# Feed-forward up products by a seven-product block scheme in 20 of 22 pairs of a two-layer decoder trunk

### What does this kernel compute?

```python
def conv_ffn(xn, conv_prev, lp):
    h = xn @ lp['ffn_w_up']                      # (tokens, 1024) @ (1024, 2 * 2816)
    u, v = h[..., :D_FF], h[..., D_FF:]
    u_full = jnp.concatenate([conv_prev.astype(u.dtype), u], axis=1)
    u_c = causal_dwconv(u_full, lp['ffn_conv_w'], lp['ffn_conv_b'])   # width 3
    y = (jax.nn.silu(u_c) * v) @ lp['ffn_w_down']
    return y, u_full[:, -(FFN_CONV - 1):]
```

### What does the change do?

Pairs 0 and 1 stay as they were. For pairs 2 to 21, the token columns are cut into two halves of 160, the 1024 features into two halves of four blocks, and u and v are the two column blocks of the output. Seven block products (four 128x128 by 160-column matmuls each) replace eight. Their operands are sums: four of the tokens, made once in a layer after the tokens have been multiplied by `rsx`, and four of the weights (128x512 each), made for every pair on VectorE one pair ahead. The seven results are combined by additions on VectorE, with three PSUM copies on ScalarE and one addition on GpSimd. The first convolution step moves from VectorE to ScalarE, and VectorE forms the hidden tile of pair j - 1 before it takes pair j out of PSUM. The cores of the diff:

```diff
+            def seven_up(l, j):
+                i = j - PLAIN
+                w = wsum[i % 2]
+                def product(p, held, moving):
+                    out = banks.open("seven", "p", l, j, p)
+                    pe.wait_ge(*banks.before("p", l, j, p))
+                    for k in range(4):
+                        last = mm(out[:, 0:HALF], held[:, k, :], moving[:, k, :], start=(k == 0), stop=(k == 3))
+                    last.then_inc(banks.full("p", l, j, p), 1)
+                u = slot("fu", j, "block", l, i, 7).rearrange("p (k c) -> p k c", k=KD)
+                if i == 0:
+                    pe.wait_ge(*on["xs_ready"].at(l, 2))
+                product(1, u[:, 0:4, :], xq[0][0])
+                if i == 0:
+                    pe.wait_ge(*on["t_up"].at(l, 4))
+                pe.wait_ge(*on["w_sum"].at(l, 4 * i + 2))
+                product(6, w[1], tsum[1])
+                product(5, w[0], tsum[0])
+                pe.wait_ge(*on["w_sum"].at(l, 4 * i + 3))
+                product(3, w[3], xq[1][1])
+                product(2, u[:, 4:8, :], xq[1][0])
+                pe.wait_ge(*on["w_sum"].at(l, 4 * i + 4))
+                product(7, w[2], tsum[2])
+                v = slot("fv", j, "block", l, i, 4).rearrange("p (k c) -> p k c", k=KD)
+                product(4, v[:, 4:8, :], tsum[3])
...
+            def weight_sums(l, i, which=(0, 1, 3, 2)):
+                n, ((u0, u1, u_here), (v0, v1, v_here)) = block_weights(l, i)
+                w = [v[:, 0:n, :] for v in wsum[i % 2]]
+                if which[0] == 0:
+                    dve.wait_ge(*u_here)
+                    dve.wait_ge(*v_here)
+                    if i >= 2:
+                        dve.wait_ge(*block_used(l, i - 2))
+                for k in which:
+                    a, b, op = ((v0, v1, ALU.add), (w[0], u0, ALU.subtract), (u0, v0, ALU.subtract),
+                                (u1, w[1], ALU.subtract))[k]
+                    if k in (1, 3):
+                        dve.wait_ge(on["w_sum"].sem, on["w_sum"].n)
+                    TTO(w[k], a, b, op).then_inc(V.fire(on["w_sum"]), 1)
...
+            def up_conv(l, j):
+                u, c = ubuf[j % 2], uc[j % 2][:, 0:UCONV]
+                dve.wait_ge(*on["c_first"].at(l, j + 1))
+                STT(c, u[:, 1:1 + UCONV], pc(l, "fc_w", NFF + j), c, ALU.mult, ALU.add).then_inc(V.step(), 1)
+                dve.wait_ge(*V.last)
+                STT(c, u[:, 2:2 + UCONV], pc(l, "fc_w", 2 * NFF + j), c, ALU.mult, ALU.add).then_inc(V.fire(on["uc_ready"]), 1)
+            def hidden(l, j):
+                full, v = ue[j % 2], vr[j % 2]
+                e, c = full[:, 0:UCONV], uc[j % 2][:, 0:UCONV]
+                dve.wait_ge(*on["u_sigmoid"].at(l, j + 1))
+                TTO(e, e, c, ALU.mult).then_inc(V.step(), 1)
+                dve.wait_ge(*V.last)
+                if j >= PLAIN:
+                    dve.wait_ge(*on["v_sum"].at(l, j - PLAIN + 1))
+                TTO(hff[:, j, 0:TP], e[:, 0:TP], v[:, 0:TP], ALU.mult).then_inc(V.step(), 1)
+                TTO(bview(hff[:, j, TP:T]), new_of(full), bview(v[:, TP:T]), ALU.mult).then_inc(V.fire(on["h_ready"]), 1)
+            def token_sums(l):
+                for f in range(2):
+                    TTO(xs[:, 4 * f:4 * f + 4, :], xg[:, 4 * f:4 * f + 4, :], spread(rsx[:, :], 1, 4),
+                        ALU.mult).then_inc(V.fire(on["xs_ready"]), 1)
+                sums(tsum, xq, on["t_up"])
+            def up_first(l, j):
+                b = banks.of("p", l, j, 2)
+                dve.wait_ge(*banks.filled("p", l, j, 2))
+                TTO(ubuf[j % 2][:, 2:2 + HALF], b[:, 0:HALF], prod_a[j % 2], ALU.add).then_inc(V.free("p", l, j, 2), 1)
+            def up_second(l, j):
+                u, n = ubuf[j % 2], TP - HALF
+                b = banks.of("p", l, j, 6)
+                dve.wait_ge(*V.last)
+                dve.wait_ge(*banks.filled("p", l, j, 6))
+                dve.wait_ge(*banks.emptied("p", l, j, 1))
+                TTO(sum_u2, b[:, 0:HALF], prod_a[j % 2], ALU.add).then_inc(V.free("p", l, j, 6), 1)
+                dve.wait_ge(*V.last)
+                dve.wait_ge(*banks.emptied("p", l, j, 5))
+                TTO(sum_u4, sum_u2, prod_df[j % 2][:, 1, :], ALU.add).then_inc(V.step(), 1)
+                dve.wait_ge(*V.last)
+                dve.wait_ge(*on["u_saved"].at(l, j - 1))
+                b = banks.of("p", l, j, 3)
+                dve.wait_ge(*banks.filled("p", l, j, 3))
+                TTO(u[:, 2 + HALF:2 + TP], b[:, 0:n], sum_u4[:, 0:n], ALU.add).then_inc(V.step(), 1)
+                us = u[:, 2 + TP:].rearrange("p (b c) -> p b c", b=NB)
+                TTO(us[:, :, 2:], bview(b[:, n:HALF]), bview(sum_u4[:, n:HALF]), ALU.add).then_inc(V.free("p", l, j, 3), 1)
+            def value_part(l, j):
...
+                TTO(sum_u3[j % 2], b[:, 0:HALF], sum_u2, ALU.add).then_inc(V.free("p", l, j, 7), 1)
...
+                for j in range(PLAIN, NFF):
+                    hidden(l, j - 1)
+                    up_second(l, j)
+                    if j - PLAIN + 1 < BLOCKS:
+                        weight_sums(l, j - PLAIN + 1, (0, 1))
+                    up_first(l, j)
+                    if j - PLAIN + 1 < BLOCKS:
+                        weight_sums(l, j - PLAIN + 1, (3, 2))
+                    up_conv(l, j)
+                    value_part(l, j)
+                hidden(l, NFF - 1)
...
+                for j in range(PLAIN, NFF):
+                    gate(j - 1)
...
+                    copy(prod_a[j % 2], b[:, 0:HALF]).then_inc(A.free("p", l, j, 1), 1)
...
+                    for n, p in ((1, 5), (0, 4)):
+                        if p == 4:
+                            conv_first(j)
+                        b = banks.of("p", l, j, p)
+                        act.wait_ge(*banks.filled("p", l, j, p))
+                        copy(prod_df[j % 2][:, n, :], b[:, 0:HALF]).then_inc(A.free("p", l, j, p), 1)
+                gate(NFF - 1)
...
+                def value_sum(j):
+                    pool.wait_ge(*banks.emptied("p", l, j, 4))
+                    pool.wait_ge(*banks.emptied("p", l, j, 7))
+                    pool.wait_ge(*on["h_ready"].at(l, j - 1))
+                    TTO(vr[j % 2].rearrange("p (a t) -> p a t", a=2), prod_df[j % 2], spread(sum_u3[j % 2], 1, 2),
+                        ALU.add).then_inc(G.fire(on["v_sum"]), 1)
```

More of the change, by code:

```diff
@@ L102 @@
 STORES = 10
+PLAIN, HALF, KK = 2, T // 2, NFF // 2
+UPS, DOWNS = NFF - PLAIN, 0
+BLOCKS = UPS + DOWNS
 class Signal:
@@ L232, in trunk @@
         cvin = mix_t[:, 0:144]
-        olat = sb("olat", HEADS * T)[:].rearrange("p (h t) -> p h t", h=HEADS)
+        olat_t = sb("olat", HEADS * T)
+        olat = olat_t[:].rearrange("p (h t) -> p h t", h=HEADS)
+        xs = olat_t[:, :].rearrange("p (k t) -> p k t", k=KD)
         kept_t = sb("kept", KEPT * 4 * PAGE_COLS)
@@ L357, in trunk @@
         vr = [view(M + 2040 + i * 340, T) for i in range(2)]
+        wsum = [[view(M + 2720 + 2048 * i + 512 * n, 512, "p (k c) -> p k c", k=4) for n in range(4)] for i in range(2)]
+        prod_a = [view(M + 6816 + HALF * i, HALF) for i in range(2)]
+        prod_df = [view(M + 7136 + T * i, T, "p (a t) -> p a t", a=2) for i in range(2)]
+        sum_u3 = [view(M + 7776 + HALF * i, HALF) for i in range(2)]
+        sum_u2, sum_u4 = view(M + 8096, HALF), view(M + 8256, HALF)
+        xq = [[xs[:, 4 * f:4 * f + 4, HALF * t:HALF * t + HALF] for t in range(2)] for f in range(2)]
+        tsum = [sq_t[:, 640 * n:640 * n + 640].rearrange("p (k t) -> p k t", k=4) for n in range(4)]
+        hq = [[hff[:, KK * f:KK * f + KK, HALF * t:HALF * t + HALF] for t in range(2)] for f in range(2)]
+        hsum = [v.rearrange("p (k t) -> p k t", k=KK) for v in
+                (view(7040, KK * HALF), kept_t[:, 0:KK * HALF], kept_t[:, KK * HALF:2 * KK * HALF],
+                 mix_t[:, 640:640 + KK * HALF])]
         fst = view(M + 9700, 352, "p (j b c) -> p j b c", j=NFF, b=NB)
@@ L398, in residual_use @@
             return (("fd", l - 1, m), ("wo", l, m), ("mwo", l, m))[which]
-        banks = Banks(nc, ctx, {"proj": [0, 1, 2], "score": [3, 4], "mix": [5, 6, 7], "late": [6, 7]})
+        banks = Banks(nc, ctx, {"proj": [0, 1, 2], "score": [3, 4], "mix": [5, 6, 7], "late": [6, 7],
+                                "seven": [3, 4, 5, 6, 7, 0, 1, 2]})
         per = {"squared": 24, "squares_added": 3, "scaled": 24, "rs_ready": 3, "lr_sq": 1, "lr_rs": 1, "lr_n": 1, "q_rs": 1,
@@ L411, in trunk @@
                "new_ready": 1, "mk_rs": 1, "mk_ready": 1, "mq_sq": 2, "mq_rs": 2, "qm_ready": 2,
-               "qblk_ready": 1, "m_max": 5, "m_norm": 5, "u_edge": NFF,
+               "qblk_ready": 1, "m_max": 5, "m_norm": 5, "u_edge": NFF, "xs_ready": 2, "t_up": 4, "t_down": 12, "w_sum": 4 * BLOCKS, "c_first": NFF, "v_sum": UPS,
+               "down_block": 2 * (KD // 2) * 2, "even_done": KD // 2,
                "uc_ready": NFF, "u_sigmoid": NFF, "h_ready": NFF, "u_saved": NFF}
```

(102 more changed lines are left out.)

### What did one profiled run look like?

The page is one execution under the profiler, slowest core; times in us unless marked ns, Lnnn a source line. Parts: engine busy times, 40 slices in busy tenths (PEclk is TensorE's granted clock), DMA queues, the critical chain, the costliest instruction groups (busy, mean ns, idle before and its releaser), DMA issues.

```text
span 1513.6 us, 18883 instructions
## 1 busy us (share of the span) xinstructions
PE 1436.1 (95%) x6560; PEld 1030.1 (68%) x6560; DVE 708.5 (47%) x1430; ACT 509.7 (34%) x1349; POOL 205.8 (14%) x322
## 2 busy tenths in 40 slices
PE   7989789999999999999999888899999999999999
PEld 5666657777766777777776566577777667777776
DVE  1355668888324444430013456588883334444200
ACT  1236437766214111110002463377662331111000
POOL 2010232111022000001100102321111120000000
PEclk9999889999899999999999998899999999999999
DMA  7330525443135443333443305244431353443333
GB/s 257 115 113 0 192 81 134 116 111 91 31 123 172 126 123 117 122 96 133 145 127 117 96 1 192 89 128 122 110 84 57 120 177 126 125 118 120 105 115 97
DMA packets 79408, 174.95 MB, mean 116 GB/s; under 512 B 11761, under 2 KB 46098, under 8 KB 78418
## 3 DMA queue, kind: packets, MB, share of 16 engines
q1 hardware_dynamic: 75664, 164.11, 35.3%
q0 software_dynamic: 3360, 9.18, 2.0%
q10 hardware_dynamic: 290, 0.45, 0.1%
HBM read 167.41 MB, written 6.29 MB: 115 GB/s over the span
## 4 chain that ended last, share of the span: by engine, by line
PE 81%; DVE 10%; ACT 4%; issue 2%; DMA 1%; SPq 1%; DVEq 0%
PE pair L458 36%; PE pair L1053 13%; PE pair L809 6%; PE pair L810 6%; PE pair L922 4%; PE bank L843 2%; DVE small L1430 2%; PE pair L899 1%; DVE small L1409 1%; PE pair L816 1%; ACT area L1598 1%; ACT area L1590 1%; PE pair L1038 1%; DVE xg L1420 1%; PE pair L1039 1%
## 5 line engine op out<-in xcount | busy, mean ns | idle before, releaser
L458 PE MATMUL pair<-xg,slot 128*128 128x320 f32 x2048 | 559.0, 434 | 9.2 <-DMA slot<-in_weights 9.2
L458 PEld LDWEIGHTS pair<-xg,slot 128*128 128x128 f32 x2048 | 389.8, 191 | 173.8 <-DMA slot<-in_weights 9.2
L1409 DVE TENSOR_REDUCE small<-sq 128x8 f32<-128x512 f32 x256 | 168.1, 682 | 54.2 <-ACT sq L1816 53.0
L1053 PE MATMUL pair<-area,slot 128*128 128x320 f32 x704 | 189.8, 432 | 0.0
L1598 ACT ACTIVATE area<-area 128x336 f32<-128x336 f32 (+4 forms) x112 | 63.5, 567 | 334.0 <-DVE area L1547 300.8
L1053 PEld LDWEIGHTS pair<-area,slot 128*128 128x128 f32 x704 | 133.8, 190 | 55.7
L1816 ACT ACTIVATE sq<-pair 128x512 f32<-128x512 f32 x256 | 152.2, 595 | 5.2 <-DVE small L1409 5.2
L1490 DVE TENSOR_TENSOR x<-x,pair 128x320 f32<-128x320 f32 x48 | 23.4, 487 | 244.0 <-PE pair L1053 174.8
L809 PE MATMUL pair<-wkq,area 128*128 128x288 f32 x320 | 107.4, 417 | 0.5 <-DMA area<-in_cache 0.5
L810 PE MATMUL pair<-wkq,area 128*128 128x288 f32 x320 | 103.8, 406 | 0.0
L1966 POOL TENSOR_SCALAR xg<-x,par 128x320 f32<-128x320 f32 x48 | 58.5, 1226 | 262.2 <-DVE x L1490 256.7
(11 more groups left out here) (392 smaller groups left out, 1689.9 us busy)
## 6 DMA issues: line engine op xcount, KB each, us to landing
slot<-in_weights SPq DMA_DIRECT2D x216, 512.0 KB, 3.6
area<-in_cache SPq DMA_DIRECT2D x160, 130.0 KB, 2.1
kept<-in_cache SPq DMA_DIRECT2D x96, 130.0 KB, 2.1
slot<-in_weights SPq DMA_DIRECT2D x18, 384.0 KB, 4.2
xg<-in_ssd_t SPq DMA_DIRECT2D x2, 1024.0 KB, 4.8
area<-in_ssd_n SPq DMA_DIRECT2D x2, 1024.0 KB, 13.6
hs_out<-area POOLq DMA_DIRECT2D x2, 1024.0 KB, 4.1
x<-in_x SPq DMA_DIRECT2D x2, 640.0 KB, 6.1
```

Source lines behind the costliest of these rows:

```text
L458: last = mm(out[:, 0:T], w[:, k, :], xg[:, k, :], start=(k == 0), stop=(k == KD - 1))
L1053: last = mm(b[:, 0:T], w[j // 8][:, j % 8, :], hff[:, j, :], start=(j == 0), stop=(j == NFF - 1))
L1409: dve.tensor_reduce(ssk[:, t % 2, 8 * j:8 * j + 8], ksq[k % 3], AX.X, ALU.add).then_inc(V.fire(on["k_summed"]), 1)
```

### How fast was the old version?

| | before |
|---|---|
| median of 3 runs | 1521.21 us (1520.59 to 1526.61) |
| the profiled execution | 1515.41 us, span 1513.6 us |
| PE busy | 1436.1 us, 95% |
| DVE busy | 708.5 us, 47% |
| ACT busy | 509.7 us, 34% |
| POOL busy | 205.8 us, 14% |
| PE's share of the chain that ended last | 81% |
| line 458 (`fu`, `fv` and the input projections), PE | 2048 instructions, 559.0 us |
| 600 to 620 us, inside the up stage of layer 0 | PE 20.00 us, DVE 8.06, ACT 2.90, POOL 1.37, clock 1.00 |

### What happened to the run time?

The kernel now needs 2.6% less time.

The changed kernel took 1481.4 us (median of 4 runs, 1478.7 to 1484.39) against 1520.9 us for the kernel before (4 runs): a ratio of 0.9736, 95% interval 0.970 to 0.9773, about 40 us faster. The profiled execution took 1478.7 us, with a span of 1476.9 us, 36.7 us less than that of before.

A forecast was written before the change was run, and what follows sets the result against it. TensorE bounds the up stage before; after the change VectorE, at about 8.0 us a pair, was to set the pace. 1521 - 24 (forty pairs) + 3 (later start) gave about 1500 us, 1481 to 1530 with 8 chances in 10.

The forecast's parts named there:

- TensorE's side of the sum: Up stage, block pairs: 56 instructions of 160 columns at 0.135 us, 7.53 us a pair, giving back 43 us at most.
- The step that failed: Block pairs: VectorE, not TensorE, sets the pace at about 8.0 us a pair; forty pairs save 24 us.
- the loop's make: VectorE's loop in block pairs: the new order puts the sigmoid into it, as the hidden tile follows its own convolution.
- the five sums out of PSUM: VectorE's additions taking products out of PSUM in each block pair: about 1.4 us of its 6.4 us of work.
- Overlaps: VectorE's instructions in a block pair: overlap brings 6.4 us of work to some 6.1 us.
- the waits between dependent steps: VectorE's loop in a block pair: these waits lengthen it from 7.4 us to about 8.0 us.
- The wait for the sigmoid: VectorE's hidden tile waits for three ScalarE functions, 1.6 us with handovers, of which the value sum covers 0.3.
- the start: First block pair of each layer: token and first weight sums delay it some 4 us; 2 to 3 us return later.
- The way to the slower side: Loop through VectorE, ScalarE and GpSimd: GpSimd's late value sum makes 9.3 us a pair, about 1550 us; slower had 0.16.

### Why the direction was right and the size half of what was measured

**The cause.** TensorE ran without a gap in the up stage and still does. It has seven block products of 1.086 us in a pair, 7.60 us, where the pair took 8.61 us. The two up stages went from 190.0 and 190.0 us to 170.3 and 171.4 us, 38.4 us in all; the profiled span fell by 36.7 us, and the median from 1520.9 to 1481.4 us. With one of the seven products made twice, the kernel took 1527.99 us, the whole gain gone and 0.6% more, part of which is a stretch of lower granted clock outside the up stage.

**TensorE's side of the sum held.** The forecast was that 160 columns cost half of 320, 0.135 us an instruction, since 128 columns with new weights had come every 0.111 us. Measured: 0.136 us, 7.60 us a pair for 7.53 foreseen. In "TensorE: Matmul & The Clock Gate", section "LDWEIGHTS (loading the stationary operand)", the Trainium skill gives a load time that is 107 ns for 128 weight columns, an estimate from its formula. The trace agrees, in that TensorE is busy without a gap at a spacing of 0.136 us, and instructions of 128 columns come every 0.111 us; the record of one load is longer, 0.19 us, but loads follow each other at the same spacing, so that they overlap. The granted clock was 1.00 in the stretches compared, 2.4 GHz, before and after.

**The step that failed: VectorE, at about 8.0 us a pair, would set the pace and leave 24 us of the gain.** Its loop took 7.67 us, only 0.07 us more than TensorE's 7.60, and in 35 or so of the 40 block pairs TensorE kept its own pace. What the forecast said of the loop's make was right: the sigmoid lies in it, as VectorE's one idle spell in a pair, 1.35 us, is ended by the sigmoid; and VectorE is the slower of the two, as it waits for no product, and the last four or five pairs of layer 0 come 7.66 us apart. With the first convolution step put back on VectorE, its loop was 8.29 us and the kernel took 1503.61 us; with nearly all of the weight sums taken out, 1480.13 us. So VectorE sits at the edge: what is taken from it gains nothing, what is added costs nearly its full time. The mechanism was right; the term of the sum that was mis-sized is the length of VectorE's loop.

**Where the 0.33 us between 8.0 and 7.67 went.** Instructions of one round add up to 6.78 us. The forecast had 6.4, since it put the five sums out of PSUM at 1.4 us: by its own rates four of 160 columns and one that is split into 96 and 64 come to 1.8 us, and they took 1.77. Overlaps gave back 0.65 us where it had taken 0.3, and the waits between dependent steps came to 0.2 us where it had 0.6. The wait for the sigmoid was 1.35 us for 1.3. Two additions that depend on each other start 0.36 us apart for 0.33 us of work, so a wait costs 0.03 us beyond the end of the instruction; and those that don't depend overlap (the sum of 160 columns starts at 588.15 us, takes 0.32, and the next instruction starts at 588.38). Without the waits the forecast had 7.4 us and 7.48 were there, as the errors in the sums out of PSUM and in the overlap cancel; what moved the total is the term for the waits. The 0.33 us are worth 13 us in 40 pairs.

**The forecast also took the start for too late.** It had VectorE's token sums and first weight sums delay the first block pair by 4 us, less 2 to 3 us returned at the end of the stage, 3 us in both layers together. In layer 0 the sums that the second product needs were done at 496.3 us, and TensorE came to that product at 497.25 us, with no wait. The forecast had no row for when VectorE can begin: it was at 484.51 us, 1.6 us after the end of pair 0's `fu`, and some 12 us later the sums were there, while TensorE still had the three plain products after that `fu` to make. In layer 1 TensorE waited twice, in the first block pair for VectorE to empty a bank of the plain pair before it, and before the down products for a copy by ScalarE:

```profile
PE pair L1096 <- DVE area L1712: 0.6, 1, 0.6
PE pair L1129 <- ACT area L1754: 0.6, 1, 0.6
```

That is the view of TensorE's waits (us in total, times, the longest), and nearly all by which layer 1's stage is longer than layer 0's; the kernel with nearly no weight sums has both waits too, of 0.7 and 0.6 us.

**A lead hid the slower loop.** In layer 0 VectorE's first weight sums were ready 1 us before TensorE needed them, and at 0.07 us a pair this lead lasts for some 15 of the 20 pairs. The rest cost 0.4 us. In layer 1 TensorE's wait in the first block pair made VectorE's lead 0.6 us longer, and it lasted to the end: from the first to the last of its block pairs TensorE took 7.61 us each. So the slower loop cost 0.4 us in all, as the kernel with nearly no weight sums also shows (169.9 us for 170.3 in layer 0, 171.4 for 171.4 in layer 1), not 40 times 0.07. A loop that is a little too long costs only after the lead is used.

The way to the slower side that the prediction named, a loop of 9.3 us by GpSimd's value sum coming late, did not come about: that sum took 0.87 us and was over before the sigmoid was. From 583.44 to 584.31 us it ran while VectorE waited:

```profile
583.44 0.87 POOL L2269 TENSOR_TENSOR area<-area 128x320 f32<-128x320 f32 x1
...
584.65 0.51 DVE L1640 TENSOR_TENSOR area<-area 128x336 f32<-128x336 f32 x1 [1.35 <-ACT area L1762]
```

### What carries over to other kernels?

Where one engine runs without a gap, arithmetic can be bought from it with idle time of another, up to the point where the two loops are equal; here 110 us of VectorE work bought 38 us of TensorE's. Write both loops out per pair, with the starts of instructions and not their durations, ask how far ahead the slower one enters, and count a wait for a function of another engine only where the order of the program leaves nothing to do meanwhile. Once the loops meet, the next microsecond taken from the feeding engine gains nothing, and the next one given to it costs in full: 0.62 us a pair cost 24.5 us in 40 pairs.

### What did the runs show of the hardware?

- Float32 instructions with 128x128 weights come every 0.269 us at 320 columns, 0.136 us at 160 and 0.111 us at 128, all at a granted clock of 1.00. At 64 columns it is no less, 0.11 us (twelve of them from 405.80 to 407.14 us in the kernel before), so that there is a floor. Splitting 320 columns in two, which stays above it, costs 8.69 us for 8.61, under 1%.
- VectorE starts an instruction that waits for nothing before the one ahead has ended, by 0.09 us at 160 columns; one that waits for that result starts 0.03 us after its end. So each dependence costs 0.12 us of start to start. "VectorE: DVE Perf Modes", section "The DRAIN you can't avoid", of the Trainium skill says of eight `tensor_copy` in a row that a semaphore after each costs nothing extra. For the additions here the trace differs, 0.36 us from start to start against 0.23, and the measurement decides: one such dependence is more than the 0.07 us that lay between the two loops.
- ScalarE's `Identity` with scale and bias took 0.67 us for 336 columns, the same step on VectorE 0.45 us; the move pays only because ScalarE has the time: it was busy for 14.98 of the 40 us from 560 to 600 us.
- TensorE's granted clock can differ between two executions at the same place. The 128 output products of layer 1's mixer took 27.11 us at 1.00 in the kernel before, and 33.49 us in the kernel with one product made twice, where the clock was 0.50 for at least ten of them. Such a stretch is larger than some of the differences that the experiments were after, so the granted clock of each is to be read before two spans are compared.
